# The decay product of a gated linear attention as one bf16 matmul over split rows

### Which function is being tuned?

```python
z = h @ w_in                       # z_lr: 16 of its columns (rank 16)
log_a = log_sigmoid((z_lr @ wa2 + ba).astype(float32)) / 16.0   # wa2: 16 x 512
o, new_state = gla_scan(q * 128**-0.5, k, v, log_a, state)      # 4 heads, per-token decay
y_c = rmsnorm(o, gla_g).reshape(B, T, 1024) * silu(g_c)
y_b = u * (tril(w_s) @ layernorm(v_b) + b_s) * silu(g_b)        # branch B, the gating unit
```

### What does the change do?

The fp32 product becomes one bf16 product over 96 live rows in six groups of 16. wa2 and z are each split in bf16 parts (high, middle, low); the groups pair high with high, middle and low, middle with high and middle, and low with high. The bias goes to ScalarE's exp. The projection weight of z_lr is copied to the six groups, so that z comes out in six copies. ScalarE takes z from the bank twice (bf16 and fp32), and GpSimd makes the middle and low parts in six instructions on 32 rows each. The first block's z is projected after iteration 15 of the 20 of stage B, and the others one step earlier than before. VectorE splits wa2 at iteration 8 of stage B. In stage C the attention norm's mean moves from VectorE into the scale of ScalarE's ln.

```diff
...
...
@@ -553,6 +560,9 @@
                 b = fill(pe, "main", ("B.g", l, it), ("B.silu", l, it))
                 mm8(pe, banks[b][:, 0:Wd], lambda k: wg[:, k, gs], lambda k: hT[:, k, c0:c0 + Wd]).then_inc(
                     *ev("pe_B", "B.full.g", l, it))
+                if it == 15:
+                    pe.wait_ge(*at("zlrep", l))
+                    pe_z(pe, l, 0, "main")
         def pe_gc(pe, l, hf, it):
@@ -565,13 +575,21 @@
             mm8(pe, banks[b][:, 0:Wd], lambda k: wv[:, k, cc * 128:(cc + 1) * 128],
                 lambda k: hT[:, k, c0:c0 + Wd]).then_inc(*ev("pe_G", "G.full", l, hf, it))
+        def pe_z(pe, l, bi, of):
+
+            wz = W[l, "zl"]
+            c0, Wd, tl = BLOCKS[bi]
+            b = fill(pe, of, ("C.z", l, bi), ("C.z", l, bi))
+            mm8(pe, banks[b][:, 0:Wd], lambda k: wz[:, k, :], lambda k: hT[:, k, c0:c0 + Wd]).then_inc(
+                *ev("pe_C", "C.full.z", l, bi))
+
         def pe_C(pe, l):
-            wz, wq, wk, wv = W[l, "zl"], W[l, "q"], W[l, "k"], W[l, "vc"]
+            wq, wk, wv = W[l, "q"], W[l, "k"], W[l, "vc"]
             turn["six"] = 0
-            for name in ("zl", "q", "k", "vc"):
+            for name in ("q", "k", "vc"):
                 pe.wait_ge(*at("w", l, name))
-            pe.wait_ge(*at("wa2", l))
-            for s in range(-6, NTILE + 1):
+            pe.wait_ge(*at("wa2s", l))
+            for s in range(-5, NTILE + 1):
                 t = s
                 if 0 <= t < NTILE:
                     R = TILES[t][1]
@@ -625,16 +643,13 @@
                 u = s + 5
                 if 0 <= u < NU:
                     bi, h, c0, Wd, tl = unit(u)
-                    pe.wait_ge(*at("C.z", l, bi))
+                    pe.wait_ge(*at("C.zs", l, bi))
                     b = fill(pe, "six", ("C.p", l, u), ("C.exp", l, u))
-                    pe.matmul(banks[b][:, 0:Wd], lhsT=wa2a[:, h * 128:(h + 1) * 128], rhs=zlT[:, 0:Wd], start=True,
+                    pe.matmul(banks[b][:, 0:Wd], lhsT=wa2s[:, h * 128:(h + 1) * 128], rhs=zpt[bi % 2][:, 0:Wd], start=True,
                               stop=True).then_inc(*ev("pe_C", "C.full.p", l, u))
-                if (s + 6) % 4 == 0 and (s + 6) // 4 < 5:
-                    bi = (s + 6) // 4
-                    c0, Wd, tl = BLOCKS[bi]
-                    b = fill(pe, "six", ("C.z", l, bi), ("C.z", l, bi))
-                    mm8(pe, banks[b][:, 0:Wd], lambda k: wz[:, k, :], lambda k: hT[:, k, c0:c0 + Wd]).then_inc(
-                        *ev("pe_C", "C.full.z", l, bi))
+                if (s + 7) % 4 == 0 and 1 <= (s + 7) // 4 < 5:
+                    bi = (s + 7) // 4
+                    pe_z(pe, l, bi, "six")
                 if 0 <= s - 1 < NTILE:
                     R = TILES[s - 1][1]
                     pe.wait_ge(*at("C.yc", l, s - 1, 3))
@@ -830,6 +845,10 @@
                     act.wait_ge(*at("B.y", l, it - 2))
                 act.activation(out=sgb[it % 2][:, 0:Wd], in_=banks[bank("B.g", l, it)][:, 0:Wd],
                                func=AF.Silu).then_inc(*ev("act_B", "B.silu", l, it))
+                if it == 16:
+                    if l == 1:
+                        act.wait_ge(*at("O.t", 0, 16, 1))
+                    act_z(act, l, 0)
         def act_gc(act, l, hf, it):
             bi, cc = divmod(it, 4)
@@ -838,13 +857,26 @@
             act.wait_ge(*at("G.full", l, hf, it))
             act.activation(out=p, in_=p, func=AF.Silu).then_inc(*ev("act_G", "G.silu", l, hf, it))
+        def act_z(act, l, bi):
+
+            Wd = BLOCKS[bi][1]
+            act.wait_ge(*at("C.full.z", l, bi))
+            if bi >= 2:
+                act.wait_ge(*at("C.full.p", l, 4 * bi - 5))
+            act.activation(out=zpt[bi % 2][:, 0:Wd], in_=banks[bank("C.z", l, bi)][:, 0:Wd],
+                           func=AF.Copy).then_inc(*ev("act_C", "C.z", l, bi))
+            if bi >= 1:
+                act.wait_ge(*at("C.zs", l, bi - 1))
+            act.activation(out=zf[:, 0:Wd], in_=banks[bank("C.z", l, bi)][:, 0:Wd],
+                           func=AF.Copy).then_inc(*ev("act_C", "C.z", l, bi))
+
         def act_C(act, l):
             act.wait_ge(*at("B.y", l, 19))
             act.wait_ge(*at("B.sgu", l))
             if l == 1:
                 for t in range(NTILE - NXO, NTILE):
                     act.wait_ge(*at("O.store", 0, t))
-            for s in range(-6, NTILE + 1):
+            for s in range(-5, NTILE + 1):
                 t = s
                 u = s + 4
                 st = stC[t % 2]
@@ -855,8 +887,8 @@
                     if u >= 3:
                         act.wait_ge(*at("C.q", l, u - 3))
                         act.wait_ge(*at("C.el", l, u - 3))
-                    act.activation(out=L, in_=banks[bank("C.p", l, u)][:, 0:Wd], func=AF.Exp, scale=-1.0).then_inc(
-                        *ev("act_C", "C.exp", l, u))
+                    act.activation(out=L, in_=banks[bank("C.p", l, u)][:, 0:Wd], func=AF.Exp, scale=-1.0,
+                                   bias=nba[:, h:h + 1]).then_inc(*ev("act_C", "C.exp", l, u))
                     act.wait_ge(*at("C.exp", l, u))
                     act.activation(out=L, in_=L, func=AF.Ln, bias=onec).then_inc(*ev("act_C", "C.ls", l, u))
                 if 0 <= t < NTILE:
@@ -887,9 +919,9 @@
                                        in_=banks[bank("C.o", l, t, h // 2)][0:R, (h % 2) * 256:(h % 2 + 1) * 256],
                                        func=AF.Square, accum_out=st[0:R, h:h + 1]).then_inc(
                             *ev("act_C", "C.sq", l, t, h))
-                    act.wait_ge(*at("C.ms", l, t))
-                    act.activation(out=st[0:R, 8:12], in_=st[0:R, 4:8], func=AF.Ln, bias=epsc[0:R, :]).then_inc(
-                        *ev("act_C", "C.ln", l, t))
+                    act.wait_ge(*at("C.sq", l, t, 3))
+                    act.activation(out=st[0:R, 8:12], in_=st[0:R, 0:4], func=AF.Ln, bias=epsc[0:R, :],
+                                   scale=1.0 / 256).then_inc(*ev("act_C", "C.ln", l, t))
                     act.wait_ge(*at("C.ln", l, t))
                     act.activation(out=st[0:R, 8:12], in_=st[0:R, 8:12], func=AF.Exp, scale=-0.5).then_inc(
                         *ev("act_C", "C.rstd", l, t))
@@ -902,14 +934,9 @@
                         act.activation(out=vb[(s + 1) % 2][0:R, hf * 512:(hf + 1) * 512],
                                        in_=banks[bank("C.v", l, s + 1, hf)][0:R, :], func=AF.Copy).then_inc(
                             *ev("act_C", "C.v", l, s + 1, hf))
-                if (s + 6) % 4 == 0 and (s + 6) // 4 < 5:
-                    bi = (s + 6) // 4
-                    Wd = BLOCKS[bi][1]
-                    act.wait_ge(*at("C.full.z", l, bi))
-                    if bi >= 1:
-                        act.wait_ge(*at("C.full.p", l, 4 * bi - 1))
-                    act.activation(out=zlT[:, 0:Wd], in_=banks[bank("C.z", l, bi)][:, 0:Wd], func=AF.Identity,
-                                   bias=e16).then_inc(*ev("act_C", "C.z", l, bi))
+                if (s + 7) % 4 == 0 and 1 <= (s + 7) // 4 < 5:
+                    bi = (s + 7) // 4
+                    act_z(act, l, bi)
                 if 0 <= s - 1 < NTILE:
                     c0, R = TILES[s - 1]
                     act.wait_ge(*at("C.full.y", l, s - 1))
@@ -1157,6 +1184,30 @@
                                              scalar=pscale[:, g:g + 1], in1=sga[it % 4][:, 0:Wd], op0=ALU.mult,
                                              op1=ALU.mult).then_inc(*ev("dve_A", "A.y", l, it))
+        def dve_wa2(dve, l):
+
+            dve.wait_ge(*at("wa2", l))
+            dve.wait_ge(*at("k.ident"))
+            if l == 1:
+                dve.wait_ge(*at("C.exp", 0, 19))
+                dve.wait_ge(*at("C.full.p", 0, 19))
+            dve.tensor_scalar(out=nba, in0=ba_c, scalar1=-1.0, scalar2=None, op0=ALU.mult, op1=ALU.bypass).then_inc(
+                *ev("dve_wa2", "nba", l))
+            dve.tensor_copy(out=wa2p, in_=wa2f).then_inc(*ev("dve_wa2", "wa2.h", l))
+            dve.wait_ge(*at("wa2.h", l))
+            dve.tensor_scalar(out=wa2s, in0=wa2p, scalar1=parts[:, 0:1], scalar2=None, op0=ALU.mult,
+                              op1=ALU.bypass).then_inc(*ev("dve_wa2", "wa2.sh", l))
+            dve.tensor_tensor(out=wa2f, in0=wa2f, in1=wa2p, op=ALU.subtract).then_inc(*ev("dve_wa2", "wa2.r1", l))
+            dve.wait_ge(*at("wa2.r1", l))
+            dve.tensor_copy(out=wa2p, in_=wa2f).then_inc(*ev("dve_wa2", "wa2.m", l))
+            dve.wait_ge(*at("wa2.m", l))
+            dve.scalar_tensor_tensor(out=wa2s, in0=wa2p, scalar=parts[:, 1:2], in1=wa2s, op0=ALU.mult,
+                                     op1=ALU.add).then_inc(*ev("dve_wa2", "wa2.sm", l))
+            dve.tensor_tensor(out=wa2f, in0=wa2f, in1=wa2p, op=ALU.subtract).then_inc(*ev("dve_wa2", "wa2.r2", l))
+            dve.wait_ge(*at("wa2.r2", l))
```

(82 more changed lines are left out.)

### What did one profiled run look like?

The page is one execution under the profiler, slowest core; times in us unless marked ns, Lnnn a source line. Parts: engine busy times, 40 slices in busy tenths (PEclk is TensorE's granted clock), DMA queues, the critical chain, the costliest instruction groups (busy, mean ns, idle before and its releaser), DMA issues.

```text
span 1678.1 us, 28701 instructions; the slowest of 8 cores (1669.0 to 1678.1 us)
## 1 busy us (share of the span) xinstructions
PE 1559.5 (93%) x9122; PEld 768.3 (46%) x9122; DVE 871.4 (52%) x1650; ACT 682.6 (41%) x1550; POOL 289.4 (17%) x339
## 2 busy tenths in 40 slices
PE   4788999999799999999877999999979999999997
PEld 1244444555444444444433444455544444444443
DVE  1266565666544344344678656556663334434455
ACT  5163515667532222222556352366763222222244
POOL 1010001334301101000443000023441001100036
PEclk9889999999899999999999999999999999999999
DMA  8944303000616375452964022300036105233056
GB/s 255 201 90 71 56 1 51 1 1 2 106 22 88 45 107 66 62 76 27 220 226 95 2 38 43 51 2 1 1 57 82 27 1 64 26 38 51 1 187 227
DMA packets 101909, 116.19 MB, mean 69 GB/s; under 512 B 8950, under 2 KB 89414, under 8 KB 100740
## 3 DMA queue, kind: packets, MB, share of 16 engines
q0 software_dynamic: 80368, 56.99, 25.5%
q1 hardware_dynamic: 21396, 57.37, 10.6%
HBM read 151.54 MB, written 19.78 MB: 102 GB/s over the span
## 4 chain that ended last, share of the span: by engine, by line
PE 79%; DVE 8%; issue 4%; DMA 4%; ACT 3%; POOL 1%; SPq 1%; DVEq 0%; ACTq 0%; POOLq 0%
PE bank L347 71%; DMA arena<-w_in 2%; PE bank L630 2%; DMA arena<-ada_w 1%; DVE arena L1354 1%; PE bank L607 1%; PE bank L609 1%; DVE arena L1172 1%; DVE arena L1366 1%; PE bank L615 1%; PE bank L644 1%; DVE arena L1387 1%; DVE arena L1338 1%; DMA arena<-sgla 1%; DVE arena L1374 1%
## 5 line engine op out<-in xcount | busy, mean ns | idle before, releaser
L347 PE MATMUL bank<-arena 128*128 128x512 bf16 (+2 forms) x7456 | 1390.1, 345 | 15.6 <-DVE arena L1209 5.2
L347 PEld LDWEIGHTS bank<-arena 128*128 128x128 bf16 (+1 forms) x7456 | 634.2, 99 | 720.7 <-issue 51.1
L1320 DVE TENSOR_TENSOR arena<-bank,arena 128x512 f32<-128x512 f32 (+1 forms) x240 | 142.8, 599 | 319.3 <-PE bank L347 313.3
L933 ACT ACTIVATE arena<-bank 128x512 f32<-128x512 f32 (+1 forms) x240 | 125.2, 523 | 445.6 <-PE bank L347 220.5
L1466 POOL TENSOR_SCALAR arena<-arena 128x256 bf16<-128x256 f32 x120 | 108.6, 922 | 43.9 <-DVE arena L1279 43.9
L1521 POOL TENSOR_TENSOR arena<-arena 128x1024 f32<-128x1024 f32 (+1 forms) x34 | 85.7, 2521 | 156.8 <-DVE arena L1338 88.2
L1223 DVE TENSOR_TENSOR arena<-arena,bank 128x512 bf16<-128x512 bf16 (+1 forms) x80 | 46.0, 593 | 76.1 <-ACT bank L839 76.1
L1441 POOL DMA_DIRECT2D arena<-w_in x22 | 19.7, 899 | 301.6 <-PE bank L347 139.6
L1297 DVE SCALAR_TENSOR_TENSOR arena<-bank,arena 128x256 bf16<-128x256 f32 (+1 forms) x136 | 56.4, 477 | 29.3 <-ACT arena L894 28.5
L839 ACT ACTIVATE bank<-bank 128x512 f32<-128x512 f32 (+1 forms) x80 | 39.4, 508 | 70.2 <-PE bank L347 70.1
L1366 DVE SCALAR_TENSOR_TENSOR arena<-bank,arena 128x512 f32<-128x512 f32 (+1 forms) x68 | 47.9, 745 | 34.5 <-ACT arena L980 34.5
(11 more groups left out here) (140 smaller groups left out, 1260.0 us busy)
## 6 DMA issues: line engine op xcount, KB each, us to landing
arena<-w_in POOLq DMA_DIRECT2D x22, 1024.0 KB, 15.0
arena<-xin SPq DMA_DIRECT2D x32, 512.0 KB, 11.1
arena<-w_in POOLq DMA_DIRECT2D x24, 512.0 KB, 14.8
arena<-ada_w SPq DMA_DIRECT2D x8, 1024.0 KB, 13.8
arena<-ada_w POOLq DMA_DIRECT2D x8, 1024.0 KB, 15.3
x1s<-arena SPq DMA_DIRECT2D x16, 512.0 KB, 4.7
arena<-x1s SPq DMA_DIRECT2D x16, 512.0 KB, 5.6
y<-arena SPq DMA_DIRECT2D x16, 512.0 KB, 3.9
```

The lines of the kernel that those rows point to most:

```text
L347: ins = pe.matmul(out, lhsT=lhs(k), rhs=rhs(k), start=(k == 0), stop=(k == n - 1))
L933: act.activation(out=gsg[i][:, 0:Wd], in_=banks[bank("M.g", l, dm, bi, i)][:, 0:Wd], func=AF.Sigmoid).then_inc(*ev("act_M", "M.sig", l, dm ...
L1320: dve.tensor_tensor(out=t_, in0=p, in1=gsg[i][:, 0:Wd], op=ALU.mult).then_inc(*ev("dve_M", "M.mul", l, dm, bi, i))
```

### How fast was the old version?

| what | value |
|---|---|
| time, median of 3 runs | 1678.24 us (1677.72 to 1680.15) |
| the profiled execution: time, span | 1679.62 us, 1678.1 us |
| TensorE busy | 1559.5 us, 93% of the span |
| VectorE, ScalarE, GpSimd busy | 52%, 41%, 17% |
| chain of waits, share of TensorE | 79% |
| window 262 to 290 us (start of stage C, layer 0): TensorE busy | 28.00 of 28.00 us, granted clock 1.00 |
| window 290 to 430 us (its steps): TensorE, VectorE, ScalarE, GpSimd busy | 136.80, 88.76, 96.00, 56.97 of 140 us |
| line 630, the decay product: 128x512 and 128x64 fp32 | 64 and 16 matmul instructions in both layers, 594 and 247 ns each |
| line 1470, GpSimd cast of 128x1024 fp32 to bf16 | 1.04 us each |

### What did the forecast say?

TensorE was taken to bound stage C. From 1678.2 us, minus 20.6 (wide products), minus 1 (narrow products, norm), plus 7 (late start), plus 1 (wa2 split) gave about 1665 us, 8 in 10 between 1658 and 1672.

### What happened to the run time?

The kernel now needs 0.71% less time.

The changed kernel takes 1668.1 us (median) against 1678.24 us; the ratio is 0.9929, 95% interval 0.9912 to 0.9946. That is 11.9 us by the ratio and 10.1 us by the medians. Executions in which the cores of one die ran at a lower granted clock than the others are left out; the kernel with the mean put back had such cores in every execution, so its cost is read from its other cores.

What follows compares the result with a forecast made beforehand.

Steps and rivals of the forecast that it cites:

- The product's rate: Stage C: each 512-column decay product falls from 0.86 to 0.215 us in bf16; 32 wide ones give back 20.6 us.
- The norm: Stage C: the attention norm's shorter chain and the eight narrow products together give back about 1 us.
- The late start of stage C: Start of stage C: p starts near 264.5 instead of 261.00, 3.5 us later in each layer, a loss of 7 us.
- GpSimd's 6 us for the split: Before p: GpSimd's six dependent instructions, three subtractions and three casts with handshakes, take about 6 us.
- The steady steps: Later steps of stage C: the split hides in GpSimd's some 5.6 us free between state scalings, 2 us of slack remaining.
- VectorE's split of wa2: Stage B: some 5 us of VectorE work, which may cost 1 us in all.

### Why the prediction held in its total, and where it did not

The main cause of the outcome is the rate of the decay product together with the norm's shorter chain: with both in the kernel before and no split of z, it took 0.985 of its time (25 us less). The split that keeps the accuracy gives back about 13 us of it, which leaves 0.9929. The terms read below say the same: a later start (3.6 us), a lower clock (1.4) and waits behind z (2.3) come, with the figures of layer 0, to 7.3 us in a layer, 14.6 us in both.

The forecast was a gain of 13 us and 10 to 12 were measured, but that is in part luck. About 7 us of cost in stage C were missed (clock and waits behind z) and 1.3 us outside it, and against them stood some 3 us from the norm and 2 us at the end of the kernel that were not foreseen either, and 1 us set aside for VectorE that was not spent.

- **The product's rate** was priced at 32 x 0.645 = 20.6 us. The size of a product was right: 0.21 us against 0.86, and a wide step of 9.32 us against 9.97. That all of it would be seen was right only because of the norm's part, which the forecast had not tied to it. With the bf16 product alone the kernel gained 0.65%, about 11 us; its wide steps took up to 9.81 us, and its first narrow steps and the end of the stage were longer too.
- **The norm** was taken together with the narrow products as about 1 us. This is the step that failed most. Put alone into the kernel before it brought 0.40%, 6.7 us, and taken out of the changed kernel it cost 16 us on the cores whose clock was not lower than before, more than the whole gain. The reading to make was in the trace of the kernel before: ScalarE waited 1.69 us for VectorE's mean in each step, then copied v (in one such step until 387.40 us), and TensorE came to these banks at 387.49. A TensorE that is faster by 0.65 us a step catches up with these copies: with the bf16 product alone it waited 0.33 us there.
- **The late start of stage C** was put at 3.5 us in each layer. From the 64-column iterations of B to the first p it was 6.55 us with z and is now 8.24 + 1.9 of z ahead: 3.6 us more. GpSimd's 6 us for the split were 5.94. With z projected four iterations earlier the cores' spans were 7 us shorter on average, 5.9 of them in the two stages C, so this cost is real. The rest of its 5 us (with the clock, below) did not come back: TensorE then waited longer for ScalarE's first exps, 2.57 us in place of 1.45, and in layer 0 the granted clock fell to 0.54 behind that wait, 1.7 us more.
- **The clock** was missed: TensorE's idle 5 us took the granted clock from 1.00 to 0.50, and the first unit of stage C lost 1.4 us by it in layer 0 and 1.8 in layer 1. With 13 redundant products put into the wait the clock stayed at 1.00 and this time came back at that place, but in layer 0 it was lost again, since the clock fell behind the next wait; the kernel's time was the same, 0.9929 of before. "TensorE: Matmul & The Clock Gate" in the Trainium skill, Part 1, names the same two levels and calls the lower one the clock of an idle array; the traces agree, with 0.50 behind an idle time of 5.0 us and 1.00 behind one of 1.04. Behind idle times of 2.0 to 2.6 us they show both, 0.50 in some places and 1.00 in others.
- **The steady steps** were said to hide the split. For GpSimd that was right, the state was never late by it. ScalarE's second copy of z was overlooked: behind the z of blocks 1 to 3 TensorE waits 0.3 to 1.5 us for an exp, 2.3 us in a layer. The longest of these waits has a second cause, a cumulative sum of VectorE that took 0.93 us longer beside GpSimd's subtraction. No run with one copy of z separates the two.
- **VectorE's split of wa2** in B was given 1 us. It cost nothing that can be seen: around iteration 8 of B, where it stands, TensorE waits in neither layer and the iterations begin 3.67 us apart as before. What the kernel lost outside stage C, 1.3 us between the gates of layer 0 and the end of B in layer 1, is the clock again: behind the same wait of 2.14 us the first 16 products of that B took 5.30 us on seven cores, where they took 3.61 before. The kernel with the bf16 product alone, which has no split, lost it too, on all eight cores. Why the clock fell there and not in the kernel before is not settled.

For a layer 0 on core 7 the terms close, from the first p to the first gate product, 187.1 us before and 178.1 after: products -10.3 (wide) and -0.55 (narrow), the norm -1.5, clock +1.4, waits behind z +2.3, together -8.7 of the 9.0 measured. The end of the kernel, from the gates of layer 1 on, is 2.1 us shorter on average (1.3 to 2.5 on the eight cores). There a VectorE instruction of one column took 2.34 us before and 0.15 after, on an unchanged line. Why its place against GpSimd's shifted is not settled.

### What carries over to other kernels?

Before pricing a faster instruction on the busiest engine, look at how close behind it the buffers of the others come free: a wait of zero in the trace may be slack of 0.09 us, and then the gain needs a second change that seems worth nothing. Where a chain of small instructions on a slow engine leads to the first use in a stage, start it in the stage before, earlier by its full length, for the idle time can cost the clock as well; then look where the wait comes back, here 7 us of an expected 10 were gained. Test the parts of a change alone and together: here 11 and 7 us made 25.

### What did the runs show of the hardware?

A two-input instruction of GpSimd held up VectorE instructions that read two SBUF inputs. Timeline of the changed kernel, core 7: the cumulative sum of one unit, beside GpSimd's subtractions, and the next one, which no subtraction met:

```profile
274.38 2.44 POOL L1513 TENSOR_TENSOR arena<-arena 32x512 f32<-32x512 f32 x2 [1.44 <-ACT arena L870]
...
275.72 2.18 DVE L1304 TENSOR_TENSOR_SCAN arena<-arena 128x512 f32<-128x512 bf16 x1 [1.71 <-ACT arena L893]
...
280.89 1.25 DVE L1304 TENSOR_TENSOR_SCAN arena<-arena 128x512 f32<-128x512 bf16 x1
```

The scan takes 2.18 us in place of 1.25, and what it takes beyond that, 0.93, is about the 1.1 us to the end of the subtractions (276.82). The same at the end of the kernel before, on core 7: a one-column addition on 64 partitions took from 1667.63 to 1669.97, the end of GpSimd's additions (1665.21 + 4.75 = 1669.96). "GPSIMD Engine Reference" in the Trainium skill, "Specifications", says that GpSimd shares its SBUF interfaces with VectorE and contends with VectorE's instructions that read two SBUF inputs; both have two, and the traces agree.

In GpSimd's costliest groups of the changed kernel (busy, mean ns), the price of an operation on 32 partitions:

```profile
L1513 POOL TENSOR_TENSOR arena<-arena 32x512 f32<-32x512 f32 x16 | 18.4, 1148 | 139.8 <-ACT arena L870 138.6
L1517 POOL CAST arena<-arena 32x512 bf16<-32x512 f32 x16 | 14.2, 885 | 2.1
```

A cast of 512 columns took 603 ns undisturbed (line 1522). On line 1517 the six of sixteen that began while VectorE's scan was under way took 1.35 us, the others 0.60; hence the mean of 885. A quarter of the partitions did not make a column cheaper: 1024 columns on 128 partitions took 1.04 us in the kernel before, 512 on 32 took 0.60.
